# A fused attention and feed-forward layer on eight cores: eleven gate chunks as filling, sigmoids by table, a weights' ring of five slots with three lent buffers, values between two score maps

### What is the reference?

```python
h = rms_norm(x, ln_mix_g[l])
qa, ka, va, cq, ckv, kpe, qc, kc, vc, ga, gb, gc = jnp.split(h @ w_in[l], offsets, axis=-1)
ya = diff_attention(...)      # 4 heads, two score maps each: softmax 0 less lambda times softmax 1
yb = mla_attention(...)       # 8 heads of 64 + 32 (rope), latent keys and values
yc = swa_sink_attention(...)  # 8 heads, window of 128
merged = (jax.nn.sigmoid(ga) * (ya @ p_a[l]) + jax.nn.sigmoid(gb) * (yb @ p_b[l])
          + jax.nn.sigmoid(gc) * (yc @ p_c[l]))
x = x + merged @ w_o[l]
x = x + conv_ffn(rms_norm(x, ln_ffn_g[l]), w_up[l], conv_w[l], conv_b[l], w_down[l])
```

### Which lines change?

Five things are changed together.

1. Three more gate chunks (ga 5 to 7) are filling, eleven in all (`FILL`); the first part has 13 gates, 10 of them beside attention c. In the first half of b, fill 4 is added ahead of the flips and fill 5 behind them; in the second half fill 9 behind the flips. Fills 5 and 9 wait for `b_pe_out` (the rotary keys copied out of their bank), and the halo's product waits for their evacuation.
2. The sigmoids are ScalarE's: table load, one Sigmoid instruction, table load back. gc's comes after the Sin instructions and `key_square(0)`, ga's in the second half of b ahead of the copies of `kb`, gb's in the second half of b after `out(1)`. VectorE's add and reciprocal are gone; it waits for the semaphore `sigmoid` before pc, pa and pb.
3. `raw` has 5 slots and `raw_y`, `raw_x` 21 (same sum), and the three `w_lo` buffers are lent as slots (`lent`) to the units from qc 0 to gc 6 and from ga 5 to wo 1. `ring()` takes the free slot whose last unit is the oldest. `q_cos` and `q_sin` moved into the buffer `z`.
4. In attention a, `values(n - 1)` stands between the two maps of `scores(n + 1)` for n = 1 and 2, ahead of `flips(n)`.
5. VectorE copies cq 0 out after the normalisation of qc, and cq 1 after that of qa (before: both within that of qa). Its evacuations of the fills are spread accordingly (fill 2 stands inside a Newton iteration).

The diff, cut to its core:

```diff
-RAW, SPLIT = 4, 3
-MORE_RAW = 22
+RAW, SPLIT = 5, 3
+MORE_RAW = 21
...
-GATES = [("g" + b, c) for b in "ca" for c in range(KC)]
-GATES_2 = 13
+GATES = [("gc", c) for c in range(KC)] + [("ga", c) for c in range(5)]
+GATES_2 = 10
+FILL = [("ga", c) for c in range(5, KC)] + [("gb", c) for c in range(KC)]
+FILL_BANK = (7, 0, 2, 3, 2, 6, 7, 2, 3, 6, 7)
...
+LENT = ((UNIT_OF["qc", 0], UNIT_OF[GATES[6]]), (UNIT_OF[FILL[0]], UNIT_OF["wo", 1]))
+LENT_SLOTS = range(RAW + MORE_RAW - SPLIT, RAW + MORE_RAW)
...
-        i = (at - U_MORE) % (RAW + MORE_RAW)
-        slot = at % RAW if at < U_MORE else RAW + i if i < MORE_RAW else (U_MORE + i - MORE_RAW) % RAW
...
+        free = list(range(RAW + (MORE_RAW if at >= U_MORE else 0)))
+        if u not in SPLIT_AT and any(a <= u <= b for a, b in LENT):
+            free += LENT_SLOTS
...
+        slot = min(free, key=lambda r: (last_in.get(r, -1), r))
...
             scores_c(0)
-            for n in (1, 2, 3):
+            for n in (1, 2, 3, 4):
                 gate(n)
...
-            for n in (4, 5):
+            for n in (5, 6):
                 gate(n)
             values_c(0)
-            for n in (6, 7):
-                gate(n)
+            gate(7)
             flips_c(1)
...
             values_c(1)
-            for n in range(10, GATES_2):
-                gate(n)
...
+                        if m and between:
+                            between()
...
                     if 1 < ahead < 4:
-                        scores(ahead)
+                        scores(ahead, (lambda: values(n - 1)) if name == "a" else None)
...
-                for n in ((2, 3), (5, 6))[half]:
-                    whole("gb", n, h_own)
+                for n in ((2, 3, 4), (7, 8))[half]:
+                    fill(n)
...
+                pe.wait_ge(s("b_pe_out"), 1)
+                fill((5, 9)[half])
...
-            def gate_exp(kind, v):
+            def sigmoid(kind, v):
+                A.preload_act_table_set("sigmoid_and_others")
                 act.wait_ge(s("ch_evac"), CHUNK_OF[kind, KC - 1] + 1)
-                A.activation(v, v, ACT.Exp, scale=-1.0).then_inc(s("gate_exp"), 1)
+                A.activation(v, v, ACT.Sigmoid).then_inc(s("sigmoid"), 1)
+                A.preload_act_table_set("natural_log_exp_and_others")
...
-                    if halo == 2 and n == 1:
-                        gate_exp("gb", sig[:, 1])
+                    if halo == 2 and n == 2:
+                        sigmoid("gb", sig[:, 1])
...
-                step(V.tensor_scalar(v, v, 1.0, None, ALU.add))
-                step(V.reciprocal(v, v))
```

More of the change, by code:

```diff
@@ L415, in low @@
             eng.wait_ge(s("unit_hi"), SPLIT_AT[u] + 1)
+            for at, (_, end) in zip((UNIT_OF["ka", 0], UNIT_OF["dn", 0]), LENT):
+                if u == at:
+                    eng.wait_ge(s("unit_used"), end + 1)
             which = nc.gpsimd if LOW_ON_POOL[u] else nc.vector
@@ L429, in unit_in @@
                 if before is not None:
-                    if before in SPLIT_AT:
+                    if before in SPLIT_AT and RAW_SLOT[before] == RAW_SLOT[u]:
                         wait_split(sp, before)
@@ L625, in gate, with fill @@
                 whole(*GATES[n], h_own)
+            def fill(n):
+                whole(*FILL[n], h_own)
             def queries_b(half):
@@ L976, in attend @@
                         pe.wait_ge(s("x_probs"), 7)
-                        whole("gb", 1, h_own)
+                        fill(1)
                     flips(n)
-                    if n >= 1 and not (n == 3 and name == "a"):
+                    if n >= 1 and name == "b":
                         values(n - 1)
@@ L1718, in _ @@
             norm(NORM_QA, qa[:], [sm("g_aq")] * 4, inv=1.0 / A_HD, lacking=True,
-                 between=tuple(lambda i=i: chunk_out("cq", i, lq[:, i, :]) for i in range(2)), rs=rs_qa)
+                 rs=rs_qa)
+            chunk_out("cq", 1, lq[:, 1, :])
             gate(0)
@@ L1871, in _ @@
             ins.then_inc(s("angles"), 1)
-            for b in range(2):
-                sigmoid(b)
             dve.wait_ge(s("rope_ready"), 1)
@@ L2018, in joined_b @@
             def joined_b():
+                dve.wait_ge(s("sigmoid"), 3)
                 for n in range(KC):
```

110 lines of the change are left out of this document (62 added, 48 removed).

### What does the profiler show before the change?

The page is one execution under the profiler, slowest core; times in us unless marked ns, Lnnn a source line. Parts: engine busy times, 40 slices in busy tenths (PEclk is TensorE's granted clock), DMA queues, the critical chain, the costliest instruction groups (busy, mean ns, idle before and its releaser), DMA issues.

```text
span 553.8 us, 8769 instructions; the slowest of 8 cores (531.1 to 553.8 us)
## 1 busy us (share of the span) xinstructions
PE 488.6 (88%) x3524; PEld 436.5 (79%) x3524; DVE 306.5 (55%) x697; ACT 177.6 (32%) x332; POOL 40.6 (7%) x39
## 2 busy tenths in 40 slices
PE   2979978997957999999888898999659899999995
PEld 1979766997957999996577377847559889999993
DVE  1695677333993665215857375755422465555653
ACT  3742032323301131114445233116001344544441
POOL 1620000003100112203000000000000000000000
PEclk9997998899997999999699599969779999999998
DMA  8992644267004411432014010601079999999701
GB/s 204 305 232 84 197 146 148 92 196 257 14 1 138 129 39 39 127 70 63 15 40 115 0 38 1 211 19 38 1 220 331 337 330 320 342 327 322 321 2 38
DMA packets 27139, 80.99 MB, mean 146 GB/s; under 512 B 2972, under 2 KB 8536, under 8 KB 26712
## 3 DMA queue, kind: packets, MB, share of 16 engines
q1 hardware_dynamic: 23648, 75.84, 42.0%
q10 hardware_dynamic: 2920, 3.50, 2.9%
q0 software_dynamic: 528, 1.07, 1.0%
HBM read 79.85 MB, written 0.54 MB: 145 GB/s over the span
## 4 chain that ended last, share of the span: by engine, by line
PE 60%; DVE 22%; DMA 7%; issue 5%; ACT 4%; SPq 1%; ACTq 0%; DVEq 0%
PE ps L592 57%; DMA raw_y<-in_units 4%; PE ps L601 3%; DVE sig L1583 2%; DMA xs<-in_xT 2%; DVE xs L1569 2%; DVE ps L1925 1%; DVE sig_c L1583 1%; DMA raw<-in_units 1%; DVE kb L2060 1%; DVE probs L1947 1%; ACT w_hi L1098 1%; ACT probs L1345 1%; DVE w_lo L417 0%; DVE stat L1460 0%
## 5 line engine op out<-in xcount | busy, mean ns | idle before, releaser
L592 PE MATMUL ps<-w_hi,hT 128*128 128x256 f32 (+2 forms) x640 | 124.5, 294 | 1.8 <-DVE hT L1561 1.8
L592 PEld LDWEIGHTS ps<-w_hi,hT 128*128 128x128 f32 x640 | 103.9, 195 | 3.7 <-issue 3.4
L592 PE MATMUL ps<-w_lo,hT 128*128 128x256 f32 (+2 forms) x320 | 93.6, 293 | 0.0
L592 PEld LDWEIGHTS ps<-h_own,raw 128*128 128x128 f32 x544 | 66.9, 201 | 12.9 <-issue 8.2
L592 PE MATMUL ps<-h_own,raw 128*128 128x130 f32 x544 | 68.9, 286 | 7.7 <-DMA raw<-in_units 3.5
L592 PEld LDWEIGHTS ps<-w_lo,hT 128*128 128x128 f32 x320 | 62.5, 195 | 0.1
L592 PEld LDWEIGHTS ps<-hf,raw_y 128*128 128x128 f32 x384 | 44.4, 190 | 3.7 <-issue 1.5
L592 PE MATMUL ps<-hf,raw_y 128*128 128x130 f32 x384 | 44.9, 275 | 2.7 <-DVE hf L2086 1.4
L417 POOL TENSOR_TENSOR w_lo<-raw,w_hi 128x1024 fp32r<-128x1024 f32 (+1 forms) x12 | 27.5, 2289 | 194.8 <-ACT w_hi L1098 194.8
L592 PE MATMUL ps<-w_hi,aT 128*128 128x512 f32 x88 | 33.7, 428 | 3.2 <-DVE aT L2099 3.2
L592 PEld LDWEIGHTS ps<-hf,raw_x 128*128 128x128 f32 x224 | 26.1, 190 | 1.3 <-DVE ff_c L2112 0.8
(11 more groups left out here) (336 smaller groups left out, 775.4 us busy)
## 6 DMA issues: line engine op xcount, KB each, us to landing
raw<-in_units SPq DMA_DIRECT2D x64, 512.0 KB, 4.7
raw_y<-in_units SPq DMA_DIRECT2D x39, 512.0 KB, 18.8
raw_x<-in_units SPq DMA_DIRECT2D x25, 512.0 KB, 18.4
xs<-in_xT SPq DMA_DIRECT2D x3, 1024.0 KB, 13.7
raw<-in_units SPq DMA_DIRECT2D x4, 256.0 KB, 9.9
xs<-in_xT SPq DMA_DIRECT2D x2, 512.0 KB, 7.9
wide<-tvec POOLq DMA_DIRECT2D x1, 1024.0 KB, 12.9
h_bias<-in_h_mask ACTq DMA_DIRECT2D x2, 512.0 KB
```

Source lines behind the costliest of these rows:

```text
L592: return pe.matmul(o, a, b, start=start, stop=stop, skip_group_check=True)
```

### How long did it take before?

| | us |
|---|---|
| median of three runs (552.75 to 554.81) | 553.9 |
| the profiled execution's own time | 555.98 |
| its span on the slowest core, core 0 | 553.8 |
| spans of cores 0 to 7 | 553.8, 535.7, 535.8, 547.6, 551.8, 531.1, 534.0, 547.2 |
| busy on core 0: TensorE, VectorE, ScalarE, GpSimd | 488.6, 306.5, 177.6, 40.6 |

### Faster or slower?

Run time went down by 5.6%.

The changed kernel took 526.9 us (median of 10 runs, 524.0 to 554.5), the kernel before, timed beside it, 558.5 (10 runs, 552.8 to 581.7). The ratio is 0.944, with a 95% interval of 0.939 to 0.950: 5.6% faster. On the 553.9 us of the first three runs that is 31 us, where 41.6 were forecast. In some executions of either kernel some cores run their dense stretches at a granted clock of 0.81 and need some per cent more time; the ratios given with an interval leave such executions out.

The account below looks back on a forecast made before the run. TensorE was taken as the bound, held up by waits and the clock dips around them. Seven terms summed to 41.6 us, taking 556.0 to 514.4; the median lies 2.1 lower, so 512 us, range 502 to 530.

Parts of the forecast that it names:

- ScalarE and the fills become the wait: Rival: table loads lie in the way in three places and clock dips remain; 523 us, chance 0.23.
- Term 1: First part up to attention c: three chunks leave, waits are filled or shortened, against bank and copy costs; 9.0 us less.
- Term 2: Ahead of b's second queries: two reciprocals leave VectorE, TensorE's 8.13 us wait goes and passes speed up; 11.1 us less.
- Term 3: Attention a: values between head 2's two maps fill a wait there; 1.0 us less.
- Term 4: Attention b: fills in TensorE's waits cost 0.7 us but keep its clock up, gaining 6.0.
- the clock stays up everywhere: Rival: filled waits in b keep every core's clock up; run time some 505 us, chance 0.17.
- Term 5: End of b: third reciprocal gone, ScalarE's loads and Sigmoid instead, so head 3's values start sooner; 6.1 us less.
- Term 6: Ahead of wo: wo 0 and 1 load early, the 5.78 us wait goes and passes behind speed up; 7.8 us less.
- rival of the starving stream: All eight cores ask for wo 2 and later units at one time; say 530 us, chance 0.10.
- Term 7: Weight stream behind wo: starts 3 us sooner with two units less in front; 1.3 us less.
- rival "slower": Denser TensorE work makes a die grant less clock in dense stretches; 562 us at 0.80, chance 0.03.
- The cores come closer: Ends of cores: core 5 gains only 26.5 us, to 504.6, stays ahead, and the cores' ends draw nearer.

Follow-up runs that it names:

- e3: Changed kernel with cq 1's copy put back between root and Newton steps of qa's normalisation; 558.0 us (kernel before 581.9 in that session).
- e6: Kernel before with only the three sigmoids moved to ScalarE's table; 541.4 us, ratio 0.973 to the kernel before.
- e9: Changed kernel with fills 4, 5, 6, 9 and 10 issuing only their first pass of eight; 551.2 us (kernel before 565.0).
- e5: Changed kernel with fills 5, 6, 9 and 10 issuing only their first pass of eight; 529.7 us, ratio 0.955 to the kernel before.
- e7: Changed kernel with two more table loads ahead of gb's Sigmoid; 549.6 us (kernel before 565.0 in that session).
- e2: Changed kernel with the residual's load issued by SyncE directly ahead of wo 2; 556.3 us (kernel before 581.9 in that session).
- e4: Changed kernel with both maps adjacent, residual loaded ahead of wo 2, and cq 1's copy back in its gap; 550.3 us (kernel before 581.9).
- e10: The kernel of e4 run again in a later session; 533.4 us (kernel before 565.0).
- e8: Changed kernel with residual loaded first, cq 1's copy back, and attention a's values ahead of both adjacent maps; 534.0 us (kernel before 554.0).

### Why the prediction held where it did, and where it did not

The median of 526.9 us lies inside the range of 502 to 530, but 15 above the likeliest 512 and outside the 506 to 519 that had the chance of 0.47. It is nearest to the 523 of the rival "ScalarE and the fills become the wait", whose mechanism did not come: the table loads cost what their rows said, and the long dips of b went. The losses came from the moved copy and the parted maps, which no rival had, and from the residual, for which one rival had the moment and not the load. So part of the hit is luck.

- *Term 1, first part (9.0, measured 7.2 on core 0, 5.7 on core 5).* From the first scores of c on, 11.6 us went on core 0, where the parts made 9.7. The wait for gate 4's bank came as priced (1.48 for 1.5). The step that failed is the price of the moved copy of cq 1: 0.7 was forecast, and the stretch that holds it grew by 4.3. I counted the copy and "the two steps behind it", and did not ask where it had stood: it had filled a gap of ScalarE's latency, and was moved behind the whole chain that this gap belongs to. The keys by qch took 3.60 us behind the wait, where cores 0 and 5 took 2.25 and 1.90 before. e3 gives back 2.0 to 3.3 of the 4.3; the rest is open. `keyed` started 6.0 us sooner on core 0 and not 9: besides, its first own chunk came 1.3 later, within the 48.5 to 52.2 of all cores before.
- *Term 2, two reciprocals (11.1, measured 12.2 and 11.1).* Right; in e6, with the sigmoids alone, the stage took 106.8 to 110.7 us (116.6 to 118.0 before).
- *Term 3, values between the maps (1.0 gain, measured 2.7 and 2.4 loss, 8.1 on core 1).* Wrong in sign. Up to the sums behind a, without the fills ahead of b, it is a loss of 3.0 and 1.9, and 8.0 on core 1; 0.8 of it on core 0 and 1.2 on core 5 are VectorE's longer wait ahead of the maxima. I took a map's passes for the same work wherever they stand. The row in hand had both maps of head 2 with a wait inside, where nothing shows that two maps overlap; head 3's 8 passes in 1.99 us, in the same timeline, would have. The Trainium skill, *TensorE: Matmul & The Clock Gate*, section "The mechanism", says that matmuls in different row groups of the array overlap. The trace agrees (8 passes in 1.99, 4 in 1.98), and the rule spoke against this part of the change.
- *Term 4, fills in b (5.3 net, measured 9.3).* Under-sized. From b's first scores to the values of head 2 in its second half core 0 went from 79.4 to 70.1 us and core 5, which had kept its clock before, from 68.6 to 70.4. The long dips are gone, so in b the rival "the clock stays up everywhere" came nearly true, though not in a. A short dip is left in each half on seven cores; core 5, windows of 4 us in the first half:

```profile
297.00:301.00 4.00, 4.00 (x19) 2.47 (x19) 1.49 (x4) 1.32 (x3) 0.34 (x2) 0.77 0.37 131
301.00:305.00 4.00, 4.00 (x18) 2.69 (x17) 3.33 (x8) 2.29 (x4) 0.00 (x0) 0.80 0.00 0
```

  Fill 4 made the gain in the first half (e9), and the thin fills cost and gave nothing there (e5).
- *Term 5, end of b (6.1, measured 5.3 on cores 0, 1 and 5).* Slightly over-sized: the values of head 3 start 3.62 us behind the start of head 2's, which was 6.88 before, so 3.3 went where 4.0 was forecast. Another 2.1 went behind them by the clock, as forecast (1.9 and 0.2), and on all three cores, which had 3.83 for those values before. The row decided rightly against a drain. The Trainium skill, *ScalarE: Activation LUTs*, section "What ACT_TABLE_LOAD costs", adds about 1.38 us to each switch; e7 measured 1.29 us for each further load, with nothing behind it.
- *Term 6, wo 0 and wo 1 (7.8, measured 8.6 on core 0, a loss of 7.4 on core 1).* The wait went. What failed is "next late would be wo 2": next late was the residual, a load on another queue, that had been early only because SyncE's list was held up behind wo 0's slot. I looked at what SyncE issues, not at who else loads in that moment. The rival of the starving stream had the cause (everything is asked for at one time) and the wrong victim.
- *Term 7 (1.3).* 3.7 on core 0, a loss of 0.3 and 0.6 on cores 1 and 5; no run tells why.
- *The rival "slower".* Its 14 dense slices are not in the earlier trace rows, which shows the granted clock and no busy share. The level came in other executions than the first profiled one: at 0.81 the stage from `keyed` to the band took 120.9 us (105.3 at 1.00) and from `up` to the end 133.0 (112.7), 36 us together, where the rival had 50 at 0.80.
- *The cores come closer.* They came from 23 us apart to 14, and no closer, since the two new losses fall on some cores and not on others. Core 1 is 13.6 us behind core 0: 7.9 of it between the projection of b and `up`, 5.5 in a.

The sum met core 0 (42.4 for 41.6) by errors that cancel: 1.8 less in term 1, 3.7 less in term 3 and 1.3 lost ahead of the first own chunk; 3.3 more in terms 4 and 5, 2.4 more in term 7 and about 1 more in each of terms 2 and 6. For the slowest of eight cores it was 13 us short.

### What carries over to other kernels?

A removed wait was also a gate: list every load of every queue that was issued in its shadow, and ask which now starts together with the stream. Filling between two instructions costs nothing only if they did not overlap; look for the same pair of passes elsewhere in the trace, adjacent, and compare the time. When an instruction that stood in a gap of a chain is moved behind the chain, price what hangs on it by the chain, and not by its own length.

### What did the runs show of the hardware?

- *Cores load in pairs.* The residual's 520 KB took 4.2 to 4.6 us on the core of each pair that asked first (counted from its own start) and 8.0 to 11.0 on the other, in the kernel before, in e2 and in e4. The Trainium skill, *HBM Reference*, section "Specifications (TRN2)", says that the two cores of a domain share its bandwidth; by that the pattern agrees.
- *A third level of TensorE's clock.* In e10, cores 2 and 4 in the same dense stretch (windows, granted clock third from the right):

```profile
130.00:170.00 40.00, 40.00 (x299) 39.75 (x299) 22.00 (x54) 11.09 (x15) 4.74 (x2) 0.81 0.30 93
```

```profile
130.00:170.00 40.00, 40.00 (x346) 39.65 (x345) 25.19 (x62) 12.10 (x16) 4.81 (x2) 1.00 0.29 94
```

  The same stage (`keyed` to the next queries) took 26.8 us at 0.81 and 23.4 at 1.00. This is the level that the rival "slower" named and that the first profile did not show in its dense stretch. By the Trainium skill, *TensorE: Matmul & The Clock Gate*, section "Seeing it yourself", it takes a whole die; the measurement differs. In e8 only cores 4 and 5 of their die had it, and cores 6 and 7 ran as dense at 1.00. What brings it on, here and not there, stays open.
- *Busy at 0.50.* TensorE stayed at the lower level for 18 us without a pause on core 1, with long passes and few weight loads (rows above); on core 0 it was back after 10 with the same list of work. What decides between the two stays open.
